# Mask add and row extreme of two attentions in one VectorE operation, with the signs turned

**Profiler page.** How to read it: one execution, slowest core, us unless ns; L and a number is a source line. 1 busy time by engine, 2 the same in 40 slices (tenths; PEclk the granted TensorE clock), 3 DMA queues, 4 the chain that set the end, 5 groups by cost and what they waited for, 6 DMA issues and landing times.

```text
span 1363.1 us, 22148 instructions
## 1 busy us (share of the span) xinstructions
PE 1310.7 (96%) x8283; PEld 1138.6 (84%) x8310; DVE 903.8 (66%) x1441; ACT 667.4 (49%) x1119; POOL 415.9 (31%) x213
## 2 busy tenths in 40 slices
PE   6999999999889999999999999999999988999998
PEld 5877999988667799997888888799999957899998
DVE  6977333346975633334664766489999986699997
ACT  5755444444454544444264454355555533455553
POOL 3005444443201444444254321120000002344453
PEclk9999999998979999999899899999999999999999
DMA  7026666645203566663475522354445414266663
GB/s 224 16 92 202 186 185 186 188 129 185 94 31 98 164 187 186 187 195 97 138 223 151 176 90 75 93 151 143 141 139 156 135 62 131 79 190 194 193 186 108
DMA packets 166365, 197.15 MB, mean 145 GB/s; under 512 B 9981, under 2 KB 131325, under 8 KB 166269
## 3 DMA queue, kind: packets, MB, share of 16 engines
q1 hardware_dynamic: 164939, 191.54, 46.4%
q10 hardware_dynamic: 1362, 4.74, 1.1%
HBM read 195.20 MB, written 1.05 MB: 144 GB/s over the span
## 4 chain that ended last, share of the span: by engine, by line
PE 69%; DVE 22%; issue 4%; ACT 2%; DMA 1%; POOL 1%; DVEq 0%; SPq 0%; ACTq 0%
PE acc L625 21%; PE wk L571 11%; PE wk L573 11%; PE wk L572 11%; DVE LO L1830 4%; DVE arena L2357 2%; PE acc L604 2%; PE wk L1061 1%; PE acc L571 1%; PE acc L1087 1%; PE acc L572 1%; PE acc L573 1%; DVE LO L447 1%; DVE arena L1841 1%; DVE arena L2356 1%
## 5 line engine op out<-in xcount | busy, mean ns | idle before, releaser
L447 POOL TENSOR_TENSOR LO<-raw,HI 128x1024 fp32r<-128x1024 f32 (+1 forms) x160 | 382.4, 2395 | 864.3 <-ACT HI L1306 822.8
L1306 ACT ACTIVATE HI<-raw 128x1024 fp32r<-128x1024 f32 (+3 forms) x382 | 364.9, 996 | 161.5 <-PE acc L625 65.6
L571 PE MATMUL wk<-XH,HI 128*128 128x256 f32 x1296 | 369.8, 285 | 4.8 <-DVE XL L1863 3.7
L572 PE MATMUL wk<-XL,HI 128*128 128x256 f32 x1296 | 366.6, 283 | 0.0
L573 PE MATMUL wk<-XH,LO 128*128 128x256 f32 x1296 | 366.5, 283 | 0.0
L447 DVE TENSOR_TENSOR LO<-raw,HI 128x1024 fp32r<-128x1024 f32 (+1 forms) x160 | 197.4, 1237 | 158.2 <-ACT HI L1306 157.8
L571 PEld LDWEIGHTS wk<-XH,HI 128*128 128x128 f32 x1296 | 248.3, 192 | 9.9 <-issue 6.0
L572 PEld LDWEIGHTS wk<-XL,HI 128*128 128x128 f32 x1296 | 248.4, 192 | 2.0
L573 PEld LDWEIGHTS wk<-XH,LO 128*128 128x128 f32 x1296 | 248.4, 192 | 0.0
L625 PE MATMUL acc<-HI,HH 128*128 128x512 f32 x424 | 131.9, 392 | 3.8 <-DVE HL L2400 3.1
L625 PE MATMUL acc<-LO,HH 128*128 128x512 f32 x424 | 131.1, 390 | 0.0
(11 more groups left out here) (361 smaller groups left out, 1942.1 us busy)
## 6 DMA issues: line engine op xcount, KB each, us to landing
raw<-in_mlp_w SPq DMA_DIRECT2D x128, 512.0 KB, 4.3
raw<-in_w_in SPq DMA_DIRECT2D x100, 512.0 KB, 4.2
raw<-in_w_up SPq DMA_DIRECT2D x44, 512.0 KB, 4.0
raw<-in_w_down SPq DMA_DIRECT2D x44, 256.0 KB, 3.2
raw<-in_att_w_in SPq DMA_DIRECT2D x16, 512.0 KB, 4.5
raw<-in_w_ssd_proj SPq DMA_DIRECT2D x16, 512.0 KB, 3.7
raw<-in_att_w_out SPq DMA_DIRECT2D x8, 512.0 KB, 4.3
raw<-in_w_out SPq DMA_DIRECT2D x8, 512.0 KB, 4.1
```

Source lines behind the costliest of these rows:

```text
L447: tensor_tensor(LO[:, s, cs], raw[:, s % 2, "ab".index(part), 0:m], HI[:, s, cs].bitcast(F32), ALU.subtract).then_inc(S(f"lo_{part}"), 1)
L571: mm(o, lh, rh, start=start, stop=False, skip_group_check=skip)
L572: mm(o, lh, rl, start=False, stop=False, skip_group_check=skip)
L1306: A(HI[:, s, j * m:(j + 1) * m], raw[:, s % 2, j, 0:m], ACT.Copy).then_inc(S(f"hi_{part}"), 1)
```

**Timings so far.**

- time, median of 3 runs: 1361.86 us (1359.85 to 1361.92)
- profiled execution, its own time: 1365.05 us
- its span in the profile: 1363.1 us
- TensorE (PE) busy: 1310.7 us, 96%
- VectorE (DVE) busy: 903.8 us, 66%
- ScalarE (ACT) busy: 667.4 us, 49%
- GpSimd (POOL) busy: 415.9 us, 31%
- chain that ended last: PE 69%, DVE 22%, issue 4%, ACT 2%

**Task.**

```python
# attention 1: only the selected, causal keys of each query count
att = jnp.einsum('btngd,btknd->btngk', qg, kg) * HEAD_DIM ** -0.5
att = jnp.where(valid, att, -jnp.inf)
p = jax.nn.softmax(att, axis=-1)
o = jnp.einsum('btngk,btknd->btngd', p, vg)

# attention 2: three groups (window, dilation), merged over the groups by their log-sum-exp
scores = jnp.einsum('znqhd,znkhd->znhqk', qb, kc) * hd ** -0.5
scores = jnp.where(mask, scores, -jnp.inf)
m = jnp.max(scores, axis=-1, keepdims=True)
p = jnp.exp(scores - m); den = jnp.sum(p, axis=-1, keepdims=True)
o = jnp.einsum('znhqk,znkhd->znqhd', p / den, vc)
```

**Patch.** In both attentions the mask addition, the row maximum and its multiplication by -1/8 become `tensor_tensor_reduce`: it adds the mask to the scores in PSUM, writes the sum to SBUF and takes the minimum along the row into one column. In attention 1 one such operation covers one head (four or two for a job), in attention 2 a whole job. The queries are scaled by -1/8 where they are copied out of PSUM or given their gain, the masks are positive, and the exponential has scale -1, so that the minimum is its bias as it stands. TensorE now waits for the end of that operation before it writes a score bank again, where it waited for the addition alone.

```diff
 # scores1 (PE)                       # scores2 (PE)
-  pe.wait_ge(S("s1_read"), n - 1)
+  pe.wait_ge(S("m1_ready"), n - 1)
-  pe.wait_ge(S("s2_read"), n - 1)
+  pe.wait_ge(S("m2_ready"), n - 1)
 # copies of the queries out of PSUM (ACT)
-tile_evac(5, qT1[:, 0:4, 0:P])
-tile_evac(6, qT1[:, 0:4, P:SEQ])
+tile_evac(5, qT1[:, 0:4, 0:P], -HD ** -0.5)
+tile_evac(6, qT1[:, 0:4, P:SEQ], -HD ** -0.5)
...
 # exps1, exps2 (ACT)
-  ACT.Exp, bias=small[...], scale=HD ** -0.5, accum_out=small[...]
+  ACT.Exp, bias=small[...], scale=-1.0, accum_out=small[...]
 # once, at the start (DVE): the gain of the queries of attention 2
+TS(cols[:, 2, R_QG:R_QG + 1], cols[:, 2, R_QG:R_QG + 1], -HD ** -0.5, None, ALU.mult)
 # mask of attention 1 (DVE)
-link(TS(kp, lf, -2e38, NEG, ALU.is_gt, ALU.mult))
-link(TT(kp[:, K - P:K], kp[:, K - P:K], caus, ALU.add))
+link(TS(kp, lf, -2e38, -NEG, ALU.is_gt, ALU.mult))
+link(TT(kp[:, K - P:K], kp[:, K - P:K], caus, ALU.subtract))
 # largest1 (DVE)
-s = p1[:, n % 3, :].rearrange("p (a k) -> p a k", a=nh)
-TT(s, wk[:, 2 + n % 2, :].rearrange("p (a k) -> p a k", a=nh),
-   keep[:, tb, 0:K].unsqueeze(1).to_broadcast([P, nh, K]), ALU.add).then_inc(S("s1_read"), 1)
-dve.wait_ge(S("s1_read"), n + 1)
-link(V.tensor_reduce(small[:, n % 2, 0, 0:nh], s, AXIS.X, ALU.max))
-TS(small[:, n % 2, 1, 0:nh], small[:, n % 2, 0, 0:nh], -HD ** -0.5, None, ALU.mult)\
-    .then_inc(S("m1_ready"), 1)
+for b in range(nh):
+    ks = slice(b * K, (b + 1) * K)
+    last = V.tensor_tensor_reduce(p1[:, n % 3, ks], wk[:, 2 + n % 2, ks], keep[:, tb, 0:K], 1.0, 3e38, ALU.add,
+                                  ALU.min, small[:, n % 2, 1, b:b + 1])
+last.then_inc(S("m1_ready"), 1)
 # masked2 (DVE)
-s = p2[:, n % 3, 0:3 * K]
-TT(s.rearrange("p (g k) -> p g k", g=3), wkf[:, o:o + 3 * K].rearrange("p (g k) -> p g k", g=3),
-   dilm[:, :, SEQ - K:SEQ], ALU.add).then_inc(S("s2_read"), 1)
-dve.wait_ge(S("s2_read"), n + 1)
-link(V.tensor_reduce(small[:, n % 2, 0, 0:1], s, AXIS.X, ALU.max))
-TS(small[:, n % 2, 1, 0:1], small[:, n % 2, 0, 0:1], -HD ** -0.5, None, ALU.mult)\
-    .then_inc(S("m2_ready"), 1)
+V.tensor_tensor_reduce(p2[:, n % 3, 0:3 * K].rearrange("p (g k) -> p g k", g=3),
+                       wkf[:, o:o + 3 * K].rearrange("p (g k) -> p g k", g=3), dilm[:, :, SEQ - K:SEQ], 1.0,
+                       3e38, ALU.add, ALU.min, small[:, n % 2, 1, 0:1]).then_inc(S("m2_ready"), 1)
```

More of the change, by code:

```diff
@@ L1504, in _, with tile_evac @@
             xT_high(2)
-            def tile_evac(n, dst):
+            def tile_evac(n, dst, scale=1.0):
                 act.wait_ge(S("qkT_psum"), n + 1)
                 b, t = dst.shape[1], dst.shape[2]
-                A(dst, accf[:, (n % 2) * 512:(n % 2) * 512 + b * t].rearrange("p (b t) -> p b t", b=b), ACT.Copy)\
-                    .then_inc(S("qkT_read"), 1)
+                A(dst, accf[:, (n % 2) * 512:(n % 2) * 512 + b * t].rearrange("p (b t) -> p b t", b=b), ACT.Copy,
+                  scale=scale).then_inc(S("qkT_read"), 1)
             def index_relu(job):
@@ L1544, in late_queries @@
                 for tb in range(TB):
-                    last = A(qT1[:, 4:8, tb * P:(tb + 1) * P], wk[:, tb, :].rearrange("p (b t) -> p b t", b=4), ACT.Copy)
+                    last = A(qT1[:, 4:8, tb * P:(tb + 1) * P], wk[:, tb, :].rearrange("p (b t) -> p b t", b=4), ACT.Copy,
+                             scale=-HD ** -0.5)
                 last.then_inc(S("q1T_read"), 1)
@@ L1553, in exps1 @@
                     ks = slice(b * K, (b + 1) * K)
-                    last = A(p1[:, n % 3, ks], p1[:, n % 3, ks], ACT.Exp, bias=small[:, n % 2, 1, b:b + 1], scale=HD ** -0.5,
+                    last = A(p1[:, n % 3, ks], p1[:, n % 3, ks], ACT.Exp, bias=small[:, n % 2, 1, b:b + 1], scale=-1.0,
                              accum_out=small[:, n % 2, 2, b:b + 1])
@@ L1634, in exps2 @@
                 s = p2[:, n % 3, 0:3 * P * (tb + 1)]
-                A(s, s, ACT.Exp, bias=small[:, n % 2, 1, 0:1], scale=HD ** -0.5,
+                A(s, s, ACT.Exp, bias=small[:, n % 2, 1, 0:1], scale=-1.0,
                   accum_out=small[:, n % 2, 2, 0:1]).then_inc(S("e2_ready"), 1)
@@ L2591, in constants @@
         ok = (dist >= 0) & (dist <= window) & (dist % dil == 0)
-        c[:, C_DIL + g * SEQ:C_DIL + (g + 1) * SEQ] = np.where(ok, 0, NEG)
+        c[:, C_DIL + g * SEQ:C_DIL + (g + 1) * SEQ] = np.where(ok, 0, -NEG)
     half = HD // 2
```

**After the run.** Change in run time: -0.56%.

The changed kernel takes 1356.61 us (median of 8 runs, 1354.65 to 1357.54) where the kernel before takes 1361.53 us beside it (median of 8, 1359.85 to 1362.89): 4.9 us less by the medians. The ratio is 0.9944, with a 95% interval of 0.9921 to 0.9966.

The account below looks back on a forecast made before the run. The prediction took TensorE, almost unbroken in both attentions, as the bound, so VectorE's savings count only where TensorE waits. Terms of 0.9, 1.3 and 0.3 us summed to 2.5 us, giving 1359.3 us, range 1354.5 to 1362.8.

Parts of the forecast that it names:

- The fused operation takes as long as the addition did, and its read-out little: Attention 1: 256-column pieces at 0.41 us plus a read-out each; a two-head job saves 0.5 us, a four-head job 0.2 us.
- 0.9 us ahead of the second job's transposes: Attention 1: two four-head jobs and one two-head job masked before the 3.27 us TensorE wait ends save 0.9 us.
- 1.3 us at the two last waits of attention 1: Two two-head jobs lie before TensorE's waits of 0.89 and 0.91 us; 1.3 us comes off these.
- 0.3 us in attention 2, and the rest idle: Last exponential and the copy behind it come earlier, saving 0.3 of a 0.4 us gap; VectorE's other savings become idle time.
- The later release of the score banks costs nothing: TensorE's later permission to write score banks again should cost nothing.
- The other side, a fused operation at half the rate: Twice the time per element, costly read-out: four-head jobs lose 0.5 us each, 1364.8 us total; chance of slower 0.13.

Follow-up runs that it names:

- second measurement: The changed kernel again, unaltered, on another chip: 1357.14 us, against a median of 1362.00 us of 23 for the kernel before; ratio 0.9982 (0.9962 to 1.0002).

**Why the prediction was right in direction and too small.**

The forecast was 1359.3 us, 2.5 us less than before; the measured medians are 1356.61 against 1361.53 us, 4.9 us less, and 1357.14 against 1362.00 us in a second measurement (there the interval of the ratio, 0.9962 to 1.0002, just contains no change). The range of 1354.5 to 1362.8 us held it. The main cause is the one that was named: in both attentions the row maximum and the multiplication left VectorE's path ahead of waits of TensorE. Like for like in the traces, attention 1 became 3.6 us shorter (43.0 to 39.3 us from the first masking to the output projection, in traces with a short fall of the clock and with none) and attention 2 2.0 us (92.0 to 90.0 us, 1.9 us of it waits of TensorE), together 5.6 us: 4.1 us of path, and 1.5 us of TensorE's clock in attention 1. With attention 1 alone changed the kernel gained 3.6 us, with attention 2 alone changed 2.2 us, by medians; the intervals of both ratios contain no change, so the causes rest on the sections.

The steps that failed are two terms of the sum. Ahead of the second job's transposes in attention 1 it had 0.9 us, where 3.0 us were measured, half of them from a clock that it put at nothing; in attention 2 it had 0.3 us, where 2.0 us were measured. A third term, 1.3 us at the end of attention 1, was too large by 0.7 us, and by luck made up for a part of that. In detail:

- **The fused operation takes as long as the addition did, and its read-out little: right, and better than estimated.** It took 0.42 us for 256 columns, as the additions of that width do (0.41). The estimated cost of pieces and read-outs was the error: the read-out of 0.08 us starts together with the next piece, so that a four-head job fell from 1.51 to 0.84 us, 0.67 us where 0.2 was estimated, and a two-head job from 1.52 to 0.69 us, 0.83 us where 0.5 was estimated. The Trainium skill ("VectorE: DVE Perf Modes", "Two Vector instructions with no wait between them") says that an operation that also writes out its accumulator is two instructions; the trace agrees, with its own record of 0.08 us.
- **0.9 us ahead of the second job's transposes: too small in two ways.** VectorE's way there became 1.5 us shorter (10.8 to 9.3 us in every trace). By its three jobs it would be 2.2 us; 0.7 us of that went into a longer wait of VectorE for the first job's exponential (0.21 us before, 0.87 now). And TensorE waits less, so its clock behind the wait changed, a term that the sum left out: the same work took 10.3 us behind a wait of 2.7 to 2.9 us and 8.8 us behind one of 1.3 us, 1.5 us more. Dummy matmuls in that wait of the kernel before, with VectorE untouched, brought the same 8.8 us, and left the path as long as before; the kernel with them took 1361.58 us, 1.3 us less by the medians, in an interval that contains no change. With the first three jobs put back in the changed kernel the wait was 2.8 us again and the same work took 10.3 us. By the sections the clock was thus a part of the gain, not most of it; a cruder sign, the mean clock of whole executions (0.988 against 0.986), would give it nearly all, and why the two disagree is not fully explained.
- **1.3 us at the two last waits of attention 1: too large.** The wait of 0.89 us vanished, that of 0.91 us stayed, since VectorE splits a weight piece for 1.2 us ahead of it, and a wait for the low part of the attention's output grew from 0.16 to 0.38 us: 0.6 us in all (21.8 to 21.2 us from the seventh job's scores to the output projection).
- **0.3 us in attention 2, and the rest idle: the term is wrong.** It is 2.0 us: where the clock stays up, TensorE waited 1.0 us for the first division, 0.7 us for a gate copy and 0.4 us for the copy at the end; 0.2 us of the last is left. The forecast read the waits from one execution in which TensorE's clock was at 0.57 there, so that slow matmuls covered the first two (its six score matmuls took 2.67 us, where 1.56 us is their time at the full clock). A later trace of the kernel before, without that fall, has all three. Most of what VectorE saves there does become idle time, as forecast: the row maximum and the multiplication took 0.75 and 0.15 us on average in each of 16 jobs, some 14 us, and 2 us of it count.
- **The later release of the score banks costs nothing: right.** No wait of TensorE for it shows in attention 1 in the first trace of the changed kernel; in attention 2 the first such wait was 0.32 us before and is 0.33 us now.
- **The other side, a fused operation at half the rate:** the trace has none of it (0.42 us for 256 columns).

The sections sum to 5.6 us and the medians to 4.9. The 0.7 us between are not explained. Executions of the changed kernel with the long wait may be a part: one of its three traces, in an execution of 1363.06 us, had 3.29 us and lost the gain in attention 1 (43.7 us), and in the second measurement five of twelve executions took 1363 us or more, in the first none of eight. So may what lies between the attentions, which took 345.7 to 349.8 us, whichever the kernel.

**What to carry to other kernels.**

A row statistic that rode along with the operation that makes the row cost next to nothing here, even cut into several pieces (0.84 us for a job, against 1.51 us with operations of its own), and signs can be turned so that it comes out ready for use. Count the gain from the waits that it ends, and ask of the trace whether a fall of the clock in that very execution hides some of them: of two more traces of the kernel before, one showed 1.0 us and the other 1.7 us of waits that the first had not. A wait of TensorE that becomes shorter can give back more than its own length, in the clock behind it: here 1.5 us.

**What the runs showed of the hardware.**

- Behind a wait of TensorE of 2.4 to 4.6 us, or late in it, the granted clock fell to 1.2 GHz in seven traces; behind waits of 0.5 to 1.3 us at the same place it stayed at 2.4 GHz in four. How long it stayed down differed between executions of one kernel, from about 3 to 10 us in the kernel before. The Trainium skill ("TensorE: Matmul & The Clock Gate", "Part 1: The HAM clock gate") says that the clock has two levels only and follows how busy TensorE has been; the traces agree: behind the wait of 3.27 us the granted clock read 0.50 of full speed from 390 to 398 us, behind that of 1.27 us 1.00.
- A wait is not a constant of a kernel: the changed kernel's wait was 1.27, 1.32 and 3.29 us, with the same 9.3 us of VectorE's path, as TensorE arrived later or earlier after a longer or shorter stretch at 1.2 GHz ahead of attention 1.
